# MoE encoder block: scatters over all 128 rows with a twice as wide gate matrix, and the next expert's rows gathered inside the up projection

### Which function is being tuned?

```python
def moe(h, w_router, b_router, w_gu, b_gu, w_down, b_down):
    logits = xt @ w_router + b_router
    top_v, top_i = lax.top_k(logits, TOP_K)          # 4 of 32 experts
    gates = jax.nn.softmax(top_v, axis=-1)
    ...
    def expert_block(args):
        xblk, e = args
        gu = xblk @ w_gu[e] + b_gu[e]                # (rows, 1024) x (1024, 2048)
        gate = jnp.minimum(gu[:, :D_EXPERT], SWIGLU_LIMIT)
        up = jnp.clip(gu[:, D_EXPERT:], -SWIGLU_LIMIT, SWIGLU_LIMIT)
        act = (up + 1.0) * (gate * jax.nn.sigmoid(SWIGLU_ALPHA * gate))
        return act @ w_down[e] + b_down[e]           # (rows, 1024) x (1024, 1024)
    ...
    out = out.at[row_tok].add(row_w[:, None] * yb)
```

### Which lines change?

- Each gate matrix `gated` is 256 wide in place of 128: the 64 slots, 128 columns that match nothing, the 64 slots again. Its transpose `gatedT` then has, for each half of the columns, 128 rows of which the other half's 64 are zero. A scatter takes all 128 rows of `y_e` where it took 64. There are still four an expert; the transposes of `gated` are four in place of two.
- From the second expert on, the gathers for the next expert stand behind the second tile of the up projection and the transposes of their rows behind the fourth, in bank MIX; the first expert has both in its down projection. They stood between up and down projection before, in the banks Y and UP.
- Of the four scatters, three stand ahead of the transposes of the activation and one behind them.
- The load of `final_g` (512 KB written) is issued ahead of the loop over the later experts, where it was issued behind it.

```diff
--- before.py
+++ after.py
@@ -85,7 +85,8 @@
     rope_cos = np.concatenate([cos, cos], 1).reshape(TT, P, ROPE).transpose(1, 0, 2).reshape(P, -1)
     rope_sin = np.concatenate([sin, -sin], 1).reshape(TT, P, ROPE).transpose(1, 0, 2).reshape(P, -1)
     slot = np.arange(CAP)
-    slots = np.tile(np.concatenate([slot, slot]), (P, 1))
+    none = np.full(CAP, -5 * SEQ)
+    slots = np.tile(np.concatenate([slot, none, none, slot]), (P, 1))
     before = (p[:, None] < p[None, :]).astype(np.float32)
     ones = np.ones((P, P))
     fold = np.tile(np.eye(E), (P // E, 1))
@@ -187,8 +188,8 @@
         pick = view("s", 1536, 2, TT, CAP)
         expert_row = view("s", 1792, 2, CAP)
         part_rows = view("s", 1920, TT, P)
-        gated = view("o", 0, 2, TT, P)
-        gatedT = view("o", 512, 2, TT, P)
+        gated = view("o", 0, 2, TT, 4 * CAP)
+        gatedT = view("o", 1024, 2, 4, P)
         bias_a = view("o", 1024, 2, SEQ + P)
         dist = arena["t"][:, 0:SEQ + P]
         log_count = arena["t"][:, SEQ + P:2 * (SEQ + P)]
@@ -354,12 +355,14 @@
                     sp.wait_ge(freed, last_in_slot(n) + 1)
                     expert_load(0, n)
 
+            sp.wait_ge(freed, N_FRONT + SPARE[2] + 1)
+            sp.dma_start(gf[:, :], final_g.rearrange("(a d) -> a d", a=1).to_broadcast([P, D])).then_inc(s_gf, 16)
             with sp.Fori(1, E // UNROLL) as i:
                 for n in range(N_FRONT, N_FRONT + UNROLL * PER_EXPERT):
                     sp.wait_ge(freed, i * (UNROLL * PER_EXPERT) + (n - RING + 1))
                     expert_load(i, n)
 
-            sp.dma_start(gf[:, :], final_g.rearrange("(a d) -> a d", a=1).to_broadcast([P, D])).then_inc(s_gf, 16)
+
             sp.wait_ge(freed, N_FRONT + E * PER_EXPERT)
             sp.wait_ge(over_ready, 1)
             any_over = sp.value_load(over[0:1, ROUNDS * E:ROUNDS * E + 1])
@@ -580,38 +583,43 @@
 
             act.activation(warm[:, 1:2], eps[:, 0:1], ACT.Sigmoid)
 
-            def take(dst, bank=MIX):
-                return act.activation(dst, ps[:, bank, :], ACT.Copy)
-
-            def take_gatedT(b, bank=MIX):
-                return act.activation(gatedT[:, b].rearrange("p a b -> p (a b)"), ps[:, bank, 0:TT * P], ACT.Copy)
+            def take_mix(dst):
+                return act.activation(dst, ps[:, MIX, :], ACT.Copy)
 
 
             act.wait_ge(gathered, 1)
-            take(x_e).then_inc(xe_ready, 1)
+            take_mix(x_e).then_inc(xe_ready, 1)
             act.wait_ge(xT_done, 1)
-            take(xT_e[:, 0]).then_inc(xT_ready, 1)
+            take_mix(xT_e[:, 0]).then_inc(xT_ready, 1)
 
             act.wait_ge(first_ps, 1)
-            take_gatedT(1, Y).then_inc(y_ready, 1)
-
-            def experts(i):
+            act.activation(gatedT[:, 1].rearrange("p a b -> p (a b)"), ps[:, Y, :], ACT.Copy).then_inc(y_ready, 1)
+
+            def experts(i, first=False):
 
                 for u in range(UNROLL):
                     e = i * UNROLL + u
 
+                    def next_tokens():
+
+                        act.wait_ge(gathered, e + 2)
+                        take_mix(x_e).then_inc(xe_ready, 1)
+                        act.wait_ge(xT_done, e + 2)
+                        take_mix(xT_e[:, (u + 1) % 2]).then_inc(xT_ready, 1)
+
+                    if not first:
+                        next_tokens()
+
                     act.wait_ge(gT_done, e + 1)
-                    take_gatedT(u % 2).then_inc(gT_ready, 1)
+                    take_mix(gatedT[:, u % 2].rearrange("p a b -> p (a b)")).then_inc(gT_ready, 1)
                     act.wait_ge(clamped, e + 1)
                     act.activation(sig, gate_c, ACT.Sigmoid, scale=ALPHA).then_inc(sig_ready, 1)
-                    act.wait_ge(gathered, e + 2)
-                    take(x_e, Y).then_inc(xe_ready, 1)
-                    act.wait_ge(xT_done, e + 2)
-                    take(xT_e[:, (u + 1) % 2], UP).then_inc(xT_ready, 1)
+                    if first:
+                        next_tokens()
                     act.wait_ge(freed, i * (UNROLL * PER_EXPERT) + (N_FRONT + (u + 1) * PER_EXPERT))
                     act.activation(y_e, ps[:, Y, :], ACT.Copy).then_inc(y_ready, 1)
 
-            experts(0)
+            experts(0, first=True)
             with act.Fori(1, E // UNROLL) as i:
                 experts(i)
 
@@ -626,11 +634,11 @@
                         with act.If(need > 0):
                             k = act.snap(done)
                             act.wait_ge(v_gathered, k + 1)
-                            take(x_e).then_inc(v_xe, 1)
+                            take_mix(x_e).then_inc(v_xe, 1)
                             act.wait_ge(v_xTd, k + 1)
-                            take(xT_e[:, 0]).then_inc(v_xT, 1)
+                            take_mix(xT_e[:, 0]).then_inc(v_xT, 1)
                             act.wait_ge(v_gTd, k + 1)
-                            take_gatedT(0).then_inc(v_gT, 1)
+                            take_mix(gatedT[:, 0].rearrange("p a b -> p (a b)")).then_inc(v_gT, 1)
                             act.wait_ge(v_cl, k + 1)
                             act.activation(sig, gate_c, ACT.Sigmoid, scale=ALPHA).then_inc(v_sig, 1)
                             act.wait_ge(v_yd, k + 1)
@@ -901,7 +909,7 @@
 
             dve.wait_ge(moe_zero, 4)
             for n in range(2):
-                a = n * CAP
+                a = n * 3 * CAP
                 last = dve.tensor_copy(gated[:, 1, :, a:a + E], routing[:, :, 0:E])
             last.then_inc(first_gates, 1)
             build_gated(0, 0, 0).then_inc(gated_ready, 1)
@@ -1244,26 +1252,27 @@
             pe.matmul(counts[:, 2 * E:3 * E], ones, chosen[:, 1, :], start=False, stop=True, skip_group_check=True).then_inc(count_done, 1)
             open_sums(1, 0)
 
-            def gather(b, bank=MIX, first=False):
+            def gather(b, first=False):
 
                 for t in range(TT):
                     if first:
                         pe.wait_ge(h2_ready, 2 * t + 2)
                     for n in range(2):
-                        last = pe.matmul(ps[n * CAP:(n + 1) * CAP, bank, :], pick[:, b, t, :], h2[:, t, n * BANK:(n + 1) * BANK],
+                        last = pe.matmul(ps[n * CAP:(n + 1) * CAP, MIX, :], pick[:, b, t, :], h2[:, t, n * BANK:(n + 1) * BANK],
                                          start=t == 0, stop=t == TT - 1)
                 return last
 
-            def turn(rows, bank=MIX):
+            def turn(rows):
 
                 for c in range(4):
-                    last = pe.transpose(ps[:, bank, c * P:(c + 1) * P], rows[:, c * P:(c + 1) * P], ident)
+                    last = pe.transpose(ps[:, MIX, c * P:(c + 1) * P], rows[:, c * P:(c + 1) * P], ident)
                 return last
 
             def turn_gated(b, bank=MIX):
 
-                for t in range(TT):
-                    last = pe.transpose(ps[:, bank, t * P:(t + 1) * P], gated[:, b, t, :], ident)
+                for n in range(2):
+                    for t in range(TT):
+                        last = pe.transpose(ps[:, bank, (2 * n + t) * P:(2 * n + t + 1) * P], gated[:, b, t, n * P:(n + 1) * P], ident)
                 return last
 
             def lhs(rows, k):
@@ -1301,8 +1310,7 @@
             def scatter(b, n):
 
                 t, half = divmod(n, 2)
-                rows = slice(half * CAP, (half + 1) * CAP)
-                return pe.matmul(ps[:, n, :], gatedT[rows, b, t, :], y_e[rows, :], start=False, stop=False, skip_group_check=True)
+                return pe.matmul(ps[:, n, :], gatedT[:, b, 2 * half + t, :], y_e, start=False, stop=False, skip_group_check=True)
 
 
             pe.wait_ge(pick_ready, 1)
@@ -1336,30 +1344,49 @@
                         pe.wait_ge(loaded[at], i * (16 * TURNS) + 16 * count)
                         return halves(at)
 
+                    def next_rows():
+
+                        pe.wait_ge(pick_ready, e + 2)
+                        gather(1 - b).then_inc(gathered, 1)
+
+                    def turn_next():
+
+                        pe.wait_ge(xe_ready, e + 2)
+                        turn(x_e).then_inc(xT_done, 1)
+
                     for k in range(KT):
                         up_tile(b, k, use(k), up_done).then_inc(freed, 1)
+                        if k == 1 and not first:
+                            next_rows()
+                        if k == 3 and not first:
+                            turn_next()
                         if k == 5:
+
+                            if not first:
+                                pe.wait_ge(xT_ready, e + 2)
                             pe.wait_ge(gated_ready, e + 1)
                             turn_gated(b).then_inc(gT_done, 1)
                         if k == 6:
                             up_biases(b)
 
                     pe.wait_ge(y_ready, e + 1)
-                    for n in range(2 * TT):
+                    for n in range(3):
                         scatter(1 - b, n)
```

(12 more changed lines are left out.)

### What does the profiler show before the change?

How to read it: one execution, slowest core, us unless ns; L and a number is a source line. 1 busy time by engine, 2 the same in 40 slices (tenths; PEclk the granted TensorE clock), 3 DMA queues, 4 the chain that set the end, 5 groups by cost and what they waited for, 6 DMA issues and landing times.

```text
span 1174.7 us, 13311 instructions
## 1 busy us (share of the span) xinstructions
PE 1133.0 (96%) x5162; PEld 464.0 (39%) x5163; DVE 222.8 (19%) x548; ACT 146.3 (12%) x306; POOL 32.2 (3%) x44
## 2 busy tenths in 40 slices
PE   7999999999999999999999999999999999999997
PEld 5758886433333333333333333333333333333332
DVE  2263322411111111111111111111111111111112
ACT  1152120300000010000110100000000000000001
POOL 1250000000000000000000000000000000000000
PEclk9999999999999999999999999999999999999999
DMA  9963343599999999999999999999999999999996
GB/s 348 352 220 144 112 170 144 219 354 384 417 416 418 416 417 418 416 419 417 418 416 419 417 418 417 418 418 418 417 418 418 418 418 418 418 418 418 418 418 243
DMA packets 93096, 434.58 MB, mean 370 GB/s; under 512 B 10544, under 2 KB 19888, under 8 KB 60656
## 3 DMA queue, kind: packets, MB, share of 16 engines
q1 hardware_dynamic: 88864, 430.34, 90.8%
q10 hardware_dynamic: 4208, 3.91, 1.1%
HBM read 433.17 MB, written 1.05 MB: 370 GB/s over the span
## 4 chain that ended last, share of the span: by engine, by line
PE 69%; DMA 16%; SPq 11%; ACT 2%; issue 1%; DVE 1%; POOL 0%; DVEq 0%; POOLq 0%
PE ps L1282 24%; DMA ring<-in_w_gate_up 16%; PE ps L1297 13%; SPq L331 11%; PE ps L1121 5%; PE ps L1253 4%; PE ps L1305 4%; PE ps L1292 3%; PE ps L1135 2%; PE ps L1198 2%; PE ps L1010 2%; PE ps L1260 1%; ACT area_g L584 1%; PE ps L1065 1%; PE ps L1029 1%
## 5 line engine op out<-in xcount | busy, mean ns | idle before, releaser
L1282 PE MATMUL ps<-ring,area_g 128*64 128x512 f32 x2024 | 460.5, 596 | 21.0 <-DMA ring<-in_w_gate_up 20.4
L1282 PEld LDWEIGHTS ps<-ring,area_g 128*64 128x64 f32 x2024 | 139.7, 137 | 310.2 <-issue 242.3
L1297 PE MATMUL ps<-ring,area_g 128*64 128x512 f32 x1024 | 226.8, 595 | 1.0
L874 DVE TENSOR_SCALAR area_g<-ps 128x512 f32<-128x512 f32 x32 | 22.1, 691 | 708.2 <-PE ps L1282 708.2
L1297 PEld LDWEIGHTS ps<-ring,area_g 128*64 128x64 f32 x1024 | 71.2, 137 | 136.0 <-issue 129.7
L1305 PE MATMUL ps<-area_s,area_o 64*128 64x512 f32 x264 | 65.6, 615 | 0.7 <-ACT area_s L612 0.7
L1253 PE MATMUL ps<-area_h,area_s 128*64 128x512 f32 x264 | 63.9, 605 | 0.1
L1292 PE MATMUL ps<-area_a,area_s 128*64 128x512 f32 x256 | 60.4, 592 | 0.0
L1121 PE MATMUL ps<-area_h,ring 128*128 128x256 f32 x256 | 56.6, 379 | 0.0
L587 ACT ACTIVATE area_o<-ps 128x256 f32<-128x256 f32 x33 | 12.6, 383 | 349.0 <-PE ps L1266 349.0
L584 ACT ACTIVATE area_g<-ps 128x512 f32<-128x512 f32 x66 | 39.4, 597 | 104.9 <-PE ps L1253 80.1
(11 more groups left out here) (171 smaller groups left out, 573.0 us busy)
## 6 DMA issues: line engine op xcount, KB each, us to landing
ring<-in_w_gate_up SPq DMA_DIRECT2D x253, 1024.0 KB, 20.4
ring<-in_w_down SPq DMA_DIRECT2D x128, 1024.0 KB, 24.3
ring<-in_w_in SPq DMA_DIRECT2D x14, 1024.0 KB, 12.6
ring<-in_w_o SPq DMA_DIRECT2D x4, 1024.0 KB, 4.8
ring<-in_w_a_out SPq DMA_DIRECT2D x2, 1024.0 KB, 12.1
ring<-in_w_b_out SPq DMA_DIRECT2D x2, 1024.0 KB, 10.4
ring<-in_w_in SPq DMA_DIRECT2D x2, 832.0 KB, 7.4
xrow<-in_x SPq DMA_DIRECT2D x2, 512.0 KB, 4.0
```

The source lines that it names most:

```text
L1282: last = pe.matmul(ps[n * CAP:(n + 1) * CAP, bank, :], lhs(xT_e[:, b], k), w[bank - GATE][:, n * BANK:(n + 1) * BANK], start=k == 0, stop= ...
L1297: last = pe.matmul(ps[n * CAP:(n + 1) * CAP, Y, :], lhs(actT, k), w[:, n * BANK:(n + 1) * BANK], start=k == 0, stop=k == KT - 1, skip_grou ...
```

### What were the times without the change?

| | |
|---|---|
| time, median of 3 | 1176.27 us (1176.12 to 1176.47) |
| the profiled execution | 1176.47 us, span 1174.7 us |
| TensorE matmul (PE) busy | 1133.0 us, 96% |
| weight load (PEld) busy | 464.0 us, 39% |
| VectorE (DVE) busy | 222.8 us, 19% |
| ScalarE (ACT) busy | 146.3 us, 12% |
| moved by DMA | 434.58 MB, mean 370 GB/s |
| granted TensorE clock, mean | 0.999 |

### What was predicted before the run?

TensorE, grown to about 30.15 us an expert, was to bound the loop from 231.46 to its end: 32 times 1.88 is 60 us, less 28.5 slack, plus about 1, so 33 us more: 1209 us, range 1200 to 1217.

### What happened to the run time?

Slower: a run takes 1.6% more time than it did.

The changed kernel takes 1195.26 us (1194.54 to 1195.49), against 1176.37 us for the kernel before on the same chip: ratio 1.0157, 95% interval 1.0145 to 1.017. It is 19 us slower; 1209 us was forecast. The prediction's "same" means within 2%, so that this clear but small slowdown falls under "same", to which it gave a chance of 0.05.

The account below looks back on a forecast made before the run.

Parts of the forecast that it names:

- Two limits close together, with 0.9 us an expert between them: Expert loop: loads take about 30.1 us an expert, TensorE 28.29 us; TensorE's slack is 28.5 us over the whole loop.
- Wide scatters no longer run in pairs: Four scatters an expert: with 128 rows two can't share the array, adding 1.6 us; two more transposes add 0.3 us.
- The moves win nothing in sum: Gathers and row transposes in the expert: new places win at most 0.1 or 0.2 us, lost again by more matmul switches.
- The strongest way to no slowdown: New order removes over 1 us of hidden waiting an expert; addition under 0.9 us, loads set the end at 1176 us.
- The tail: After the loop: the last four scatters, which nothing covers, add about 1 us.

### Why was the prediction right in its main mechanism and too high in its time?

**The main cause, shown.** The kernel is 19 us slower because TensorE's work for one expert grew from 28.22 to 29.72 us, more than the slack that it had against the loads. The wide scatters and their two more transposes add 1.93 us to it, and the new order takes 0.43 us off. Before, TensorE alone (28.23 us an expert with the loop's turns, from the first down projection at 252.81 us) would have started the last down projection at about 1127.9 us, while the loads held it to 1158.09: a slack of about 30.2 us over the loop. In the changed kernel the same 31 intervals take 924.5 us where they would have taken 875.1: 1.51 us more in each, and another 2.5 us in the one from the fourth down projection to the fifth, which holds two sets of gathers and row transposes. That is 49.4 us; the first down projection starts 1.5 us earlier, and 47.9 less the slack of 30.2 is 17.7 us, by which the last one is later (1175.82 us). In the changed kernel PE is busy for 300.00 of 300 us in mid-loop, and it waits for no load in any expert.

**Two limits close together, with 0.9 us an expert between them (right; its reading a little off).** The forecast took 28.29 us for TensorE's expert and a slack of 28.5 us; that interval holds a turn of the loop, and 28.23 us and 30.2 us are what the trace gives. The four kernels whose experts take TensorE 29.46, 29.72, 30.15 and 30.59 us took 1185.78, 1195.26, 1208.24 and 1221.99 us: each 0.1 us more an expert costs about 3 us, as over 31 intervals. The kernel before, at 28.22 us, lies on the flat part, and by its slack (an estimate: 30.2 us over 31 intervals) about 1 us more brings it to the point where TensorE begins to set the end. The loads' own 30.1 us an expert is not that point, as they have a lead when the experts start, and the slack has to be summed over it.

**Wide scatters no longer run in pairs (right, and nearly in its size).** The forecast put 1.6 us for the four scatters and 0.3 us for two more transposes, 30.15 us for the expert. With only these two done, and the old order kept, the scatters took 3.63 us in place of 1.91 (1.72 more), the transposes 0.21 us more, and the expert 30.15 us (1.93 more); the kernel took 1208.24 us. That the expert comes to the very figure of the forecast is part luck: it started from 0.07 us too much and added 0.05 us too little. Padding half of the rows with zeros buys nothing by itself: the narrow scatters of the kernel before run two at a time, and a wide one runs alone. A narrow one that is left alone is no quicker (1.12 us from start to end of two records, 1.02 us for a wide one). What lets two share the array is only in part shown. In another order of the four, in which neighbours mostly use the same 64 rows, they still ran two at a time and took 1.92 us. So either two on the same rows can run at once, or a pair reaches past the direct neighbour; no run tells which.

The Trainium skill, TensorE: Matmul & The Clock Gate, "Why this matters for your kernels", states the like of 32 rows: "K=32 single mm = same time as K=128; gain is tile concurrency". For 64 rows the trace agrees in so far as a lone one is no shorter and the gain comes from running two at a time.

**The moves win nothing in sum (wrong; this step made the miss).** The forecast said that gathers, row transposes and the rest stood back to back, so that new places could win 0.1 or 0.2 us and would lose as much by switches. The new order in fact takes 0.43 us off the expert once the scatters are wide, and the kernel's time falls from 1208.24 us to 1195.26 us by it: 13 us, nearly all of the 14 us by which the forecast was too high. By stretch, from the old order with wide scatters to the new one: gathers 1.86 to 1.71 us, the eight transposes of rows and activation 1.45 to 1.02 us (0.44 and 0.58), and six tiles of the up projection, now cut into three runs, 10.40 to 10.57 us. What was missed is a wait that PE's own row doesn't show. The transposes of the next rows waited for ScalarE's copy of the gathered rows (0.34 us ahead of their weight loads), and the down projection for VectorE's copy of the transposed activation (0.26 us). Each wait was covered only in part by the other's transposes, in 1.45 us that hold only about 1 us of transposes.

The 13 us are not 0.43 us times 31 alone. In the profiled executions the last down projection starts 14.5 us earlier than in the old order: 10.5 us come from the 31 intervals, although the one that holds two sets is longer than in the old order, and 4.0 us from before the first down projection, about 3 us of them because the first expert has its gathers and row transposes inside the down projection.

**What fills the wait.** The gain belongs to the fourth scatter. With all four wide scatters ahead of the transposes of the activation, PE stands still for 0.79 us ahead of the down projection and the kernel takes 1221.99 us, more than with the old order. So moving the gathers and row transposes away costs 0.44 us an expert, since it uncovers VectorE's copy (0.69 us), and putting one scatter of about 0.9 us into the gap returns 0.87 us. The forecast did not see this gap, and put no term on the place of the fourth scatter.

**The two halves don't add up.** With wide scatters the new order saves 0.43 us an expert; with narrow scatters it costs 1.24 us, and that kernel took 1185.78 us, 9 us more than before. Its third and fourth scatters run alone (three take 1.98 us, where four took 1.99), and PE waits 0.43 us for the activation. So neither half alone holds the time of before, and the wide scatters cost only 0.26 us an expert in the new order (29.72 against 29.46), but 1.93 us, with their transposes, in the old one: in the new order three wide ones last long enough for the activation to be ready (VectorE's last step of it ends 0.4 us before they give way).

**The strongest way to no slowdown** was that the new order takes out more than 1 us of hidden waiting. It took out 0.43 us: the direction was real, the size under half of what was needed.

**The tail** was put at 1 us for the four last scatters; from the start of the last down projection to the end of the span it grew from 16.6 to 17.0 us (1174.7 - 1158.09 and 1192.8 - 1175.82), 0.4 us. The earlier load of `final_g` is worth nothing there: with wide scatters alone, and that load in its old place, this stretch is 17.0 us too.

### What carries over to other kernels?

Where a chain of short steps (matmul, copy on another engine, transpose, copy) sits in a loop, compare start to start over the whole block with the sum of what the records need when they stand alone, and look at the waits of the weight loads too; the excess is waiting that an independent matmul of the right length can fill, and its place is worth as much as the work. Here matmuls over half of the rows were only cheap in pairs: one that was left alone cost as much as a full one. When TensorE and the loads run within a few per cent of each other behind a deep prefetch, sum the slack over the loop, since a gain or a loss per turn counts only beyond it.

### What was not expected of the hardware?

Records of 64-row matmuls ran two at a time (x2 in the short stretches) both in the order 0, 1, 2, 3 and in 0, 2, 1, 3, with 1.91 and 1.92 us for the eight, though in the second order only the middle two neighbours use different rows. How they pair there stays open. With three ahead of the transposes and one behind them, the third and the fourth ran alone. And the DMA engines showed the same share and rate (1.02, 418 GB/s) whether loads or TensorE set the pace; the time from issue to landing told them apart (20.4 against 14.2 us).
